# Forgetting attention in a fused two-block layer: output made turned with the values stationary, weights scaled by GpSimd instead of VectorE

**Trace summary.** The page is one execution under the profiler, slowest core; times in us unless marked ns, Lnnn a source line. Parts: engine busy times, 40 slices in busy tenths (PEclk is TensorE's granted clock), DMA queues, the critical chain, the costliest instruction groups (busy, mean ns, idle before and its releaser), DMA issues.

```text
span 910.2 us, 12629 instructions
## 1 busy us (share of the span) xinstructions
PE 896.1 (98%) x5039; PEld 765.6 (84%) x5039; DVE 589.0 (65%) x846; ACT 447.9 (49%) x631; POOL 112.7 (12%) x83
## 2 busy tenths in 40 slices
PE   9999999999999999999999999999989999999998
PEld 6887887888978999988888889888878888889886
DVE  5378988996786666744456747877756565554542
ACT  6265356854535555533344436645544544444430
POOL 0431225655110000000000002100100000000200
PEclk9999999999999999999999999999999999999999
DMA  8874542344235666555567635534541565554562
GB/s 289 206 239 141 184 139 92 127 118 116 92 114 166 185 185 184 185 185 185 185 206 280 184 94 186 185 93 139 184 139 32 170 201 188 184 173 151 188 216 69
DMA packets 83554, 149.74 MB, mean 165 GB/s; under 512 B 8480, under 2 KB 16208, under 8 KB 83376
## 3 DMA queue, kind: packets, MB, share of 16 engines
q1 hardware_dynamic: 80352, 144.55, 49.6%
q10 hardware_dynamic: 2528, 3.63, 1.1%
q0 software_dynamic: 624, 0.87, 0.8%
HBM read 147.59 MB, written 1.44 MB: 164 GB/s over the span
## 4 chain that ended last, share of the span: by engine, by line
PE 86%; DVE 7%; ACT 2%; DMA 2%; POOL 1%; issue 1%; SPq 0%; POOLq 0%; DVEq 0%; ACTq 0%
PE gemm L494 63%; PE mixbank L978 5%; PE gemm L978 5%; DMA raw<-in_w_in_dram 2%; DVE mix L2012 2%; PE mixbank L555 2%; DVE w_lo L1783 1%; PE mixbank L677 1%; PE mixbank L652 1%; PE mixbank L1146 1%; PE mixbank L839 1%; ACT w_hi L1244 1%; POOL mix L2602 1%; PE gemm L566 1%; PE mixbank L663 1%
## 5 line engine op out<-in xcount | busy, mean ns | idle before, releaser
L1783 DVE TENSOR_TENSOR w_lo<-raw,w_hi 128x2048 fp32r<-128x2048 f32 (+3 forms) x131 | 285.2, 2187 | 194.7 <-ACT w_hi L1244 194.5
L1244 ACT ACTIVATE w_hi<-raw 128x2048 fp32r<-128x2048 f32 (+3 forms) x140 | 255.3, 1832 | 181.0 <-DMA raw<-in_w_in_dram 55.7
L494 PE MATMUL gemm<-w_hi,s_hi 128*128 128x512 f32 (+3 forms) x784 | 208.6, 386 | 1.0 <-issue 0.5
L494 PE MATMUL gemm<-w_lo,s_hi 128*128 128x512 f32 (+3 forms) x784 | 201.7, 377 | 0.1
L494 PE MATMUL gemm<-w_hi,s_lo 128*128 128x512 f32 (+3 forms) x784 | 201.7, 377 | 0.0
L494 PEld LDWEIGHTS gemm<-w_lo,s_hi 128*128 128x128 f32 x784 | 142.7, 188 | 27.6 <-DVE w_lo L1783 0.3
L494 PEld LDWEIGHTS gemm<-w_hi,s_lo 128*128 128x128 f32 x784 | 142.7, 188 | 27.5
L494 PEld LDWEIGHTS gemm<-w_hi,s_hi 128*128 128x128 f32 x784 | 139.6, 188 | 27.7 <-issue 2.8
L2569 POOL TENSOR_TENSOR sm<-sm 128x2 f32<-128x2 f32 (+5 forms) x14 | 23.6, 1690 | 491.2 <-DVE sm L1827 312.1
L2563 POOL TENSOR_TENSOR w_lo<-raw,w_hi 128x2048 fp32r<-128x2048 f32 x9 | 41.3, 4599 | 158.8 <-ACT w_hi L1244 158.8
L1261 ACT ACTIVATE mix<-gemm,sm 128x512 f32<-128x512 f32 (+2 forms) x25 | 16.3, 651 | 57.5 <-PE gemm L494 57.5
(11 more groups left out here) (347 smaller groups left out, 1166.5 us busy)
## 6 DMA issues: line engine op xcount, KB each, us to landing
raw<-in_w_in_dram SPq DMA_DIRECT2D x40, 1024.0 KB, 5.1
raw<-in_w_mlp_up_dram SPq DMA_DIRECT2D x16, 1024.0 KB, 5.6
raw<-in_w_mlp_down_dram SPq DMA_DIRECT2D x16, 1024.0 KB, 5.1
raw<-in_w_gate_dram SPq DMA_DIRECT2D x10, 1024.0 KB, 5.2
raw<-in_w_up_dram SPq DMA_DIRECT2D x10, 1024.0 KB, 5.1
raw<-in_w_down_dram SPq DMA_DIRECT2D x10, 1024.0 KB, 5.1
raw<-in_w_out_dram SPq DMA_DIRECT2D x8, 1024.0 KB, 5.1
raw<-in_w_xkv_dram SPq DMA_DIRECT2D x8, 1024.0 KB, 5.1
```

Source lines behind the costliest of these rows:

```text
L494: return nc.tensor.matmul(G[b % 2][t][:, 0:width], lhs, rhs, start=kt == 0 and not (low_x or low_w), stop=kt == blk["kt"] - 1 and (low_x i ...
L1244: nc.scalar.activation(w_hi[:, n % SLOTS, 0:kn, 0:width], raw[:, n % SLOTS, 0:kn, 0:width], ACT.Copy)\
L1783: V.tensor_tensor(w_lo[:, s, 0:kn, 0:width], raw[:, s, 0:kn, 0:width], w_hi[:, s, 0:kn, 0:width].bitcast(F32), ALU.subtract)\
```

**Starting point.**

| what | value |
|---|---|
| time, median of 3 (lowest to highest) | 912.12 us (911.52 to 912.45) |
| profiled execution: its own time, and its span | 912.0 us, 910.2 us |
| TensorE matmuls busy | 896.1 us, 98% of the span |
| VectorE busy | 589.0 us, 65% |
| ScalarE busy | 447.9 us, 49% |
| GpSimd busy | 112.7 us, 12% |
| chain that ended last, TensorE's share | 86% |

**Reference program.**

```python
fox = forgetting_attention(fq, fk, fv, log_f)      # (1, 256, 8, 64)
    # per block of 128 queries, keys 0:kend, causal
    # logits = q.k / 8 + F_t - F_s ;  p = softmax(logits)
    # out = einsum('bhqk,bhkd->bhqd', p, v)
fox = fox.reshape(B, T, 512)
h = h + concatenate([ret, fox], -1) @ w_out        # ret: gated retention, 512 wide
...
kv = rmsnorm(mem, g_mem) @ w_xkv                   # for the cross-attention after it
```

**Modification.** TensorE's weighed sum takes the values (128 keys x 64) as the stationary operand and the turned weights as the moving one, so that the output comes out with features on partitions, heads in pairs on the two column halves. As the reciprocal sum can't be applied per partition there, the weights are scaled before they are transposed: VectorE only makes the reciprocal (`inverted`), and GpSimd multiplies. ScalarE copies the output to a new tile `FOXT`, and high and low parts of the second half of the mixer's output are made from that tile; its eight transposes go.

```diff
+        FOXT = view(ar2, 11280, 4, SEQ)
@@ TensorE, attention
                 def turned(k):
                     g = g0 + k
-                    pe.wait_ge(sem("att_exp"), g + 1)
+                    pe.wait_ge(sem("att_norm" if features_out else "att_exp"), g + 1)
...
+                def weighed_features(k):
+                    t, heads = work[k]
+                    g = g0 + k
+                    pe.wait_ge(sem("att_ptc"), g + 1)
+                    if k >= 1:
+                        pe.wait_ge(sem("out_copied"), NT + k)
+                    per = keys_of(work, k) // P
+                    for j, h in enumerate(heads):
+                        o = M[3][64 * (j % 2):64 * (j % 2) + 64, P * (j // 2):P * (j // 2) + P]
+                        for s in range(per):
+                            last = nc.tensor.matmul(o, values(h, s), exps_turned[:, g % 2, (j * per + s) * P:][:, 0:P], start=s == 0, stop=s == per - 1)
+                    last.then_inc(sem("att_out"), 1)
...
-            mm(B_O2, turned=24, quarters=[0])
-            turn(lambda kt, t: MG2[:, t, P * kt:P * kt + P], lambda q: [("att_norm", 12)], banks=range(2, 4))
-            mm(B_O2, turned=24, quarters=[1, 2, 3])
+            mm(B_O2, turned=24)
@@ ScalarE
+            def fox_out(k):
+                t, heads = WORK_A[k]
+                n = len(heads) // 2
+                act.wait_ge(sem("att_out"), len(WORK_A) + k + 1)
+                dst = FOXT[:, heads[0] // 2:heads[0] // 2 + n, P * t:P * t + P]
+                nc.scalar.activation(dst, M[3][:, 0:P * n].rearrange("p (a b) -> p a b", a=n), ACT.Copy).then_inc(sem("out_copied"), 1)
...
                 if k >= 4:
                     split(B_O2, k - 4)
+                if k >= 2:
+                    fox_out(k - 2)
+            fox_out(4)
             turn_hi(banks=range(2))
             project(B_KV + 3, KV[:, 0, D + NCOL:2 * D], rs4)
-            turn_hi(banks=range(2, 4))
+            fox_out(5)
+            act.wait_ge(sem("out_copied"), NT + 6)
+            for q in range(2, 4):
+                sig(nc.scalar.activation(s_hi[:, 2 * q:2 * q + 2, :], FOXT[:, 2 * q - 4:2 * q - 2, :], ACT.Copy), "turn_hi")
@@ VectorE, attention
+                def inverted(k):
+                    hs = work[k][1]
+                    g = g0 + k
+                    a = 4 * (g % 8)
+                    dve.wait_ge(sem("att_exp"), g + 1)
+                    V.reciprocal(RSUM[:, a:a + len(hs)], SUMS[:, a:a + len(hs)]).then_inc(sem("scales_in"), 1)
+
                 for k in range(n + 2):
+                    if 1 <= k <= n and dst is None:
+                        inverted(k - 1)
                     if k < n:
                         greatest(k)
                     if 1 <= k <= n:
                         turned(k - 1)
-                    if k >= 2:
+                    if k >= 2 and dst is not None:
                         normed(k - 2)
                     yield k
...
-            for k in attention(WORK_A, 1.0, 64, fox_mask, LM2, PTS2,
-                               lambda t, hs: MG2[:, t, NCOL + 64 * hs[0]:NCOL + 64 * hs[-1] + 64].rearrange("p (a b) -> p a b", b=64)):
+            for k in attention(WORK_A, 1.0, 64, fox_mask, LM2, PTS2):
                 if k in (1, 3):
                     split(B_KV + 3, k // 2)
...
-            turn_lo(banks=range(2, 4))
+            for q in range(2, 4):
+                dve.wait_ge(sem("turn_hi"), seen["turn_lo"] + 1)
+                k = slice(2 * q, 2 * q + 2)
+                sig(V.tensor_tensor(s_lo[:, k, :], FOXT[:, 2 * q - 4:2 * q - 2, :], s_hi[:, k, :].bitcast(F32), ALU.subtract), "turn_lo")
@@ GpSimd, between power("ret") and power("xk")
+            for k, (t, heads) in enumerate(WORK_A):
+                pool.wait_ge(sem("scales_in"), k + 1)
+                n = keys_of(WORK_A, k)
+                g = len(WORK_A) + k
+                a = 4 * (g % 8)
+                rows = LM2[:, g % 2, :].rearrange("p (a b) -> p a b", b=n)
+                pool.tensor_tensor(rows, rows, spread(RSUM[:, a:a + len(heads)], 2, n), ALU.mult).then_inc(sem("att_norm"), 1)
```

More of the change, by code:

```diff
@@ L304, in build @@
         WR = view(ar2, 7184, 3072)
-        MG2 = view(ar2, 10256, NT, D)
+        MG2 = view(ar2, 10256, NT, NCOL)
+        FOXT = view(ar2, 11280, 4, SEQ)
         MEM = view(ar2, 12304, NT, D)
@@ L634, in _, with attention @@
             groups = [0]
-            def attention(work, queries, keys, values, width, exps, exps_turned):
+            def attention(work, queries, keys, values, width, exps, exps_turned, features_out=False):
                 g0, n = groups[0], len(work)
@@ L687, in attention @@
                     if k >= 2:
-                        weighed(k - 2)
+                        (weighed_features if features_out else weighed)(k - 2)
                 groups[0] += n
@@ L1074, in _ @@
             pe.wait_ge(sem("mem_in"), 16)
-            turn(lambda kt, t: MEM[:, t, P * kt:P * kt + P], lambda q: [("ret_oc", q - 1)] if q >= 2 else [])
+            turn(lambda kt, t: MEM[:, t, P * kt:P * kt + P], lambda q: [("out_copied", q - 1)] if q >= 2 else [])
             mm(B_KV, turned=20)
@@ L1097, in _ @@
             for k in attention(WORK_A, lambda h: [qaT[0:66, h, :]], lambda h: [kaT[0:66, h, :]],
-                               lambda h, s: P2F[:, s, FV - 2048 + 64 * h:FV - 2048 + 64 * h + 64], 64, LM2, PTS2):
+                               lambda h, s: P2F[:, s, FV - 2048 + 64 * h:FV - 2048 + 64 * h + 64], 64, LM2, PTS2, features_out=True):
                 if k == 0:
@@ L1265, in turn_hi @@
                 for q in banks:
-                    act.wait_ge(sem("turn_pe"), seen.get("turn_hi", 0) + 1)
+                    seen["turn_pe"] = seen.get("turn_pe", 0) + 1
+                    act.wait_ge(sem("turn_pe"), seen["turn_pe"])
                     if norm is None:
@@ L1608, in _ @@
                 act.wait_ge(sem("ret_o"), t + 1)
-                nc.scalar.activation(MG2[:, t, 0:NCOL], M[2 + t][:, :], ACT.Copy).then_inc(sem("ret_oc"), 1)
+                nc.scalar.activation(MG2[:, t, 0:NCOL], M[2 + t][:, :], ACT.Copy).then_inc(sem("out_copied"), 1)
             turn_hi(NORMS["mem"])
@@ L1687, in _ @@
                     query_sums(1).then_inc(sem("x_sqq"), 1)
-            act.wait_ge(sem("x_sc"), 1)
+            act.wait_ge(sem("scales_in"), len(WORK_A) + 1)
             for k, (t, heads) in enumerate(WORK_X):
@@ L1699, in _ @@
             for k, (t, heads) in enumerate(WORK_X):
-                act.wait_ge(sem("turn_pe"), seen["turn_hi"] + 1)
+                seen["turn_pe"] += 1
+                act.wait_ge(sem("turn_pe"), seen["turn_pe"])
                 dst = s_hi[:, 2 * heads[0]:2 * heads[0] + 4, P * t:P * t + P]
@@ L1944, in _, with attention @@
             groups = [0]
-            def attention(work, scale, width, mask, lm, pts, dst):
+            def attention(work, scale, width, mask, lm, pts, dst=None):
                 g0, n = groups[0], len(work)
@@ L2331, in _ @@
             for t in range(NT):
-                dve.wait_ge(sem("ret_oc"), t + 1)
+                dve.wait_ge(sem("out_copied"), t + 1)
                 ins = V.tensor_reduce(MU[:, 8 * t:8 * t + 8], ret[t], AX_X, ALU.add)
@@ L2442, in _ @@
             dve.wait_ge(sem("root"), root("xq"))
-            V.tensor_scalar(XSC, RNX[:, 8:16], 1 / 16, None, ALU.mult).then_inc(sem("x_sc"), 1)
+            V.tensor_scalar(XSC, RNX[:, 8:16], 1 / 16, None, ALU.mult).then_inc(sem("scales_in"), 1)
             link(V.tensor_scalar(RNX[:, 8:16], RNX[:, 8:16], -1 / 16, None, ALU.mult))
@@ L2465, in cross_copied @@
                 if k >= 2:
-                    dve.wait_ge(sem("turn_pe"), 28 + k - 1)
+                    dve.wait_ge(sem("turn_pe"), 26 + k - 1)
                 V.tensor_copy(PTS2[:, k % 2, :], M[2][:, :]).then_inc(sem("att_ptc"), 1)
```

**Estimate beforehand.** TensorE was taken to bound the kernel in the attention, from 588 to 647 us. Waits +5.0, transposes -0.8 and overlap -0.6 gave +3.6 us: 915.6 us, between 913.0 and 917.6, with chance 0.75 for slower.

**Outcome.** Change in run time: +0.65%.

The changed kernel takes 918.23 us (917.89 to 918.74, four executions) against 912.16 us (911.52 to 912.45) for the kernel before beside it: a ratio of 1.0065, 95% interval 1.0051 to 1.0079, or 6.1 us slower. Forecast were 915.6 us, 913.0 to 917.6. The direction was right, the size was not. The profiled execution took 918.74 us, its span is 916.9 us.

The account below looks back on a forecast made before the run.

Parts of the forecast that it names:

- That TensorE would wait for VectorE's order: Attention: group k-1's reciprocal stands at the top of VectorE's turn k, behind turn k-1's leftovers, so scaled weights reach TensorE late.
- The size of the waits: Before the attention's weight transposes: 0.95 us, about 0.45 more, 4.0 late in all by the fourth group, last 1.0 more; +5.0.
- The term for GpSimd's product: Scaling of the attention's weights between reciprocal and transposes: 1.3 us on GpSimd, taken from a 128x512 product.
- each wait of TensorE was priced at its own length: Attention's waits entered the sum as +5.0 us, with no term for TensorE's clock behind them.
- The transposes' 0.8 us: Eight transposes of the second half of the attention's output leave TensorE: -0.8 us.
- The overlap of column halves: Attention's weighed sums: two heads overlapping on column halves save a few tenths per group, -0.6 us in groups no wait covers.

**Why the prediction was right in direction and too small in size.**

**The main cause.** The changed kernel is 6.1 us slower (918.23 against 912.16 us) because TensorE, which sets the time here, now waits for softmax weights that GpSimd can only scale once VectorE has made a reciprocal, and VectorE makes it at the top of its next turn, behind what the turn before left there: for the fourth group a low part and the retention's gate. The waits, ahead of the transposes of the second, third, fourth and sixth group's weights, are 0.58, 0.19, 2.25 and 0.64 us, 3.66 together. The longest is also followed by 8 us at a granted clock of 0.55 to 0.60, which cost 3.17 us more. With 0.79 us taken off for the eight transposes that are gone, 3.66 + 3.17 - 0.79 = 6.04 us, where the stretch from the first logits to the transposes of `x` grew by 6.18, from 58.85 to 65.03 us. With only the fourth group's reciprocal moved ahead of the low part and the gate, the kernel took 914.38 us, 2.1 above the kernel before beside it (912.27): 4.0 of the 6.1 us hang on the place of that one instruction.

**That TensorE would wait for VectorE's order: right.** The prediction put the reciprocal behind VectorE's other work, and waits in front of the second, third, fourth and sixth group's transposes, and none before the fifth. The trace has them exactly there. GpSimd's speed was the smaller part: with the product given back to VectorE at the same place the kernel took 917.8 us, 5.6 above the kernel before, though its waits came to 2.34 us in the traced execution, not 3.66.

**The size of the waits: 5.0 us forecast, 3.66 us measured.** The term for GpSimd's product was too large, 1.3 us, from another 128x512 product of the kernel before, against 1.04 us measured, and it stands in each wait. That is most of the difference, and the rest wasn't taken apart. The four waits were put at about 0.95, 0.45, 2.6 and 1.0 us, and came to 0.58, 0.19, 2.25 and 0.64.

**The step that failed: each wait of TensorE was priced at its own length.** The sum had +5.0 us of waits, -0.8 for the transposes and -0.6 for overlap; what the clock would cost behind a long wait was put at nothing, without a reason. The kernel before with one wait of 2.53 us added, and nothing of the change, took 916.85 us against 912.23, 4.6 us more, and its trace shows a clock of 0.59 behind the wait. The changed kernel with the fourth group's wait filled by two unused products took 916.04 us, though the transposes behind the wait came no sooner; in its traced execution the clock stayed at 1.00, and from the fourth group's transposes to the fifth's it took 4.90 us, where the changed kernel took 8.07. With the fourth group's reciprocal moved ahead of the low part and the gate, the long wait was gone and the clock there was 1.00. The waits of 0.58 and 0.64 us left the clock at 1.00. Waits and transposes as measured give +2.9 us without the clock; the clock's 3.17 us more than double that. The forecast of +3.6 us came as near as it did because two other sizes, the waits 1.3 us too long and the overlap 0.6 us too good, left 0.7 us too much between them: that is luck.

**The transposes' 0.8 us: right, 0.79 us.** The eight transposes of the attention's output were gone and nothing took their place on TensorE.

**The overlap of column halves: over-counted.** The prediction took 0.6 us off for two heads' products running at once on the two column halves. A weighed sum did go from 0.84 to 0.59 us. But the four transposes ahead of it went from 0.44 to between 0.53 and 0.59 us and the logits behind it from 0.73 to 0.78, so that a turn without a wait takes 4.87 us against 4.94: 0.07 us for each, and over the whole stretch, which grew by 0.14 us more than the 6.04 above, nothing is left of it. The Trainium skill, "TensorEngine Tiling (Array Packing)", Key Properties, says that a change of tiling mode drains TensorE; the longer steps on both sides of the weighed sum agree with that, but no run here took the drain by itself.

**Not settled.** With all reciprocals early the kernel took 914.54 us, still 2.3 above the kernel before, where 0.8 below it was to be expected from the transposes. Its trace shows 2.5 us of waits that remain, on GpSimd products of 3.01 us and on a copy by ScalarE; whether another order would free the 0.8 us wasn't tried. When the clock falls is open too. Behind the fourth group's wait it fell in every trace where TensorE idled 1.91 to 2.53 us there; but later, near 680 us, TensorE idles 2.48 to 2.78 us in all seven kernels, and the clock behind that fell in four of the traces, that of the kernel before among them, and stayed at 1.00 in three. So the length of an idle stretch alone doesn't decide it, and that the two unused products kept the clock is likely, not shown. It also blurs the medians: the kernel with VectorE multiplying took 914.7 to 918.5 us at mean clocks of 0.997 to 0.993, and the kernel with only the fourth reciprocal early took 911.7 and 912.1 us at 1.000 and 0.999 but 913.7 to 915.2 at 0.996 to 0.998.

**What to carry to other kernels.**

Before an operation of an off-path engine is put into the chain of the bound one, list what stands ahead of it in program order in the turn where it lands; here a reciprocal of 0.16 us made a wait of 2.25 us. Price an idle stretch of TensorE of some 2 us at more than its length, as the work behind it may run at 1.2 GHz: here 2.25 us cost 5.4. It did not happen behind every idle stretch of that length here. And when work goes to GpSimd, look at what VectorE does at that moment, since the same product took 1.04 us beside some of its operations and 3.01 beside others.

**What the runs showed of the hardware that was not expected.**

**The clock fell after the work had resumed.** In the changed kernel the granted clock was 1.00 from 611.0 to 613.6 us, when TensorE was idle but for 0.36 us, and 0.55 from 613.6 to 617.0, when it was busy for 3.39 of 3.40 us. It was back at 1.00 by 621.7 us. With two unused products of 512 columns inside the wait it stayed at 1.00 in the one execution that was traced.

**A longer idle stretch did not always lower it.** Ahead of the cross-attention's logits, near 680 us, TensorE idled 2.48 us in the trace of the kernel before and 2.78 us in that of the changed kernel; the clock behind it fell to 0.55 and 0.50 in a 2 us window, and the 24 products there took 7.24 and 7.16 us. With all reciprocals early, with only the fourth early, and with the wait filled, the idle stretch was 2.78 us as well, the clock stayed at 1.00, and the 24 products took 6.20 us, with a wait of 0.71 us for ScalarE in them.

**GpSimd and VectorE slowed each other.** A 128x512 product by GpSimd took 1.04 us in all six groups of the changed kernel, where VectorE meanwhile read PSUM, worked on a few columns or idled. It took 1.94 us beside a product of VectorE that takes 1.20 (with all reciprocals early), and 3.0 us beside VectorE's subtraction of two SBUF operands (the low part), three times in the kernel with all reciprocals early and once in that with only the fourth early. Two products of VectorE for the gate (128x512, both operands in SBUF) that began before GpSimd was done took 2.13 us together, not 1.29. The Trainium skill, "SBUF — State Buffer", section "SBUF: two separate sides", says that the two engines share a pair of ports as an exclusive lock, also where VectorE has two SBUF inputs against a GpSimd operation that reads SBUF, and that the loser waits for the whole instruction; the trace agrees: 1.04 us behind most of the subtraction's 2.27 makes about the 3.01.
